# Latent attention's scores taken by pairs of heads, with two buffers for the turned weights

### Which function is being tuned?

```python
def mla_mixer(h, cos, sin, w_in, g_q, w_q_up, g_kv, w_kv_up, w_out):
    ...
    scale = (MLA_NOPE + MLA_ROPE) ** -0.5          # 128 and 64
    def block(args):                               # 4 blocks of 128 queries
        qn_b, qr_b, idx = args
        s = (jnp.einsum('bqhd,bkhd->bhqk', qn_b, k_nope)
             + jnp.einsum('bqhd,bkd->bhqk', qr_b, k_rope)).astype(jnp.float32) * scale
        ...
        p = jax.nn.softmax(jnp.where(mask, s, -jnp.inf), axis=-1)
        return jnp.einsum('bhqk,bkhd->bqhd', p.astype(v.dtype), v)
```

### What does the change do?

Items are renumbered so that two heads alternate: tile 0 of heads 0 and 1, then tile 1 of both, and so on. TensorE issues the scores of two items at once: both plain products, then both rotated ones; the rotated product of the even head reads partitions 0 to 63, that of the odd head partitions 64 to 127. The scores of items i + 2 and i + 3 are issued ahead of turning item i, for even i. There are two `pTt`, one for the even and one for the odd head. The products with the values of a pair of heads come after the first tiles of the next pair. VectorE's and ScalarE's order by item number is as it was.

```diff
+        R.take(2, DC * UNIT)
+        pTt = [pTt, R.take(TT, T)]
...
+        def head_and_tile(i):
+
+            pair, at = divmod(i, 2 * TT)
+            return 2 * pair + at % 2, at // 2
...
-            def scores(i):
-                h, t = divmod(i, TT)
+            def score_pair(i):
+
+                t = head_and_tile(i)[1]
+                n = (t + 1) * P
                 if i >= 4:
-                    need("att_p", i - 3)
-                n = (t + 1) * P
-                r0 = 64 * (h % 2)
-                e.matmul(sbank(i, n), qn[:, h, t * P:(t + 1) * P], kn[:, h, 0:n], start=True, stop=False)
-                mm = e.matmul(sbank(i, n), qr[r0:r0 + 64, h // 2, t * P:(t + 1) * P],
-                              cT6[r0:r0 + 64, 5, 0:n], start=False, stop=True)
-                inc(mm, "att_s")
+                    need("att_p", i - 2)
+                for j in range(2):
+                    h = head_and_tile(i + j)[0]
+                    e.matmul(sbank(i + j, n), qn[:, h, t * P:(t + 1) * P], kn[:, h, 0:n], start=True, stop=False)
+                for j in range(2):
+                    h = head_and_tile(i + j)[0]
+                    mm = e.matmul(sbank(i + j, n), qr[64 * j:64 * j + 64, h // 2, t * P:(t + 1) * P],
+                                  cT6[64 * j:64 * j + 64, 5, 0:n], start=False, stop=True)
+                    inc(mm, "att_s")
...
-            for i in range(3):
-                scores(i)
+            score_pair(0)
             for i in range(ITEMS):
-                if i + 3 < ITEMS:
-                    scores(i + 3)
+                if i % 2 == 0 and i + 2 < ITEMS:
+                    score_pair(i + 2)
                 turn(i)
-                if i and i % TT == 0:
-                    head_out(i // TT - 1)
+                h, t = head_and_tile(i)
+                if h >= 2 and t == 0:
+                    head_out(h - 2)
+            head_out(MLA_H - 2)
             head_out(MLA_H - 1)
...
-                if t == 0 and h:
-                    need("att_o", h)
-                inc(e.activation(pTt[:, 0:t + 1, t * P:(t + 1) * P],
+                if t == 0 and h >= 2:
+                    need("att_o", h - 1)
+                inc(e.activation(pTt[h % 2][:, 0:t + 1, t * P:(t + 1) * P],
...
-                if i > TT and i % TT == 1:
-                    low_out(i // TT - 1)
+                if h >= 2 and t == 1:
+                    low_out(h - 2)
+            low_out(MLA_H - 2)
             low_out(MLA_H - 1)
```

More of the change, by code:

```diff
@@ L1417, in head_out @@
             def head_out(h):
-                need("att_pt", TT * (h + 1))
+                need("att_pt", 2 * TT * (h // 2) + 2 * TT - 1 + h % 2)
                 if h >= 2:
@@ L1423, in head_out @@
                     mm = e.matmul(ps[:, 6 + h % 2, q * P:T], vt[:, q, h * VDIM:(h + 1) * VDIM],
-                                  pTt[:, q, q * P:T], start=(q == 0), stop=(q == TT - 1))
+                                  pTt[h % 2][:, q, q * P:T], start=(q == 0), stop=(q == TT - 1))
                 inc(mm, "att_o")
-            for i in range(3):
-                scores(i)
+            score_pair(0)
             for i in range(ITEMS):
-                if i + 3 < ITEMS:
-                    scores(i + 3)
+                if i % 2 == 0 and i + 2 < ITEMS:
+                    score_pair(i + 2)
                 turn(i)
-                if i and i % TT == 0:
-                    head_out(i // TT - 1)
+                h, t = head_and_tile(i)
+                if h >= 2 and t == 0:
+                    head_out(h - 2)
+            head_out(MLA_H - 2)
             head_out(MLA_H - 1)
@@ L2224, in evac_p @@
             def evac_p(i):
-                h, t = divmod(i, TT)
+                h, t = head_and_tile(i)
                 need("att_t", i + 1)
-                if t == 0 and h:
-                    need("att_o", h)
-                inc(e.activation(pTt[:, 0:t + 1, t * P:(t + 1) * P],
+                if t == 0 and h >= 2:
+                    need("att_o", h - 1)
+                inc(e.activation(pTt[h % 2][:, 0:t + 1, t * P:(t + 1) * P],
                                  ps[:, 2 + i % 2, 0:(t + 1) * P].rearrange("p (a k) -> p a k", k=P), ACT.Copy), "att_pt")
             def exp_p(i):
-                n = (i % TT + 1) * P
+                n = (head_and_tile(i)[1] + 1) * P
                 need("att_m", i + 1)
@@ L2244, in _ @@
                     exp_p(i + 2)
-                h, t = divmod(i, TT)
+                h, t = head_and_tile(i)
                 evac_p(i)
[L2247 to L2250, removed]
+                if t == 0 and h >= 2:
+                    inc(e.activation(n_hi[:, h - 2, :], ps[:, 6 + h % 2, :], ACT.Copy), "att_oh")
+            for h in range(MLA_H - 2, MLA_H):
+                need("att_o", h + 1)
+                inc(e.activation(n_hi[:, h, :], ps[:, 6 + h % 2, :], ACT.Copy), "att_oh")
             skip(4)
@@ L2934, in peak @@
             def peak(i):
-                t = i % TT
-                n = (t + 1) * P
+                n = (head_and_tile(i)[1] + 1) * P
                 b = sbank(i, T)
```

### Where does the old version spend its time?

The page is one execution under the profiler, slowest core; times in us unless marked ns, Lnnn a source line. Parts: engine busy times, 40 slices in busy tenths (PEclk is TensorE's granted clock), DMA queues, the critical chain, the costliest instruction groups (busy, mean ns, idle before and its releaser), DMA issues.

```text
span 3044.2 us, 26784 instructions
## 1 busy us (share of the span) xinstructions
PE 2669.6 (88%) x9041; PEld 1599.6 (53%) x9041; DVE 1475.5 (48%) x3288; ACT 623.3 (20%) x1309; POOL 1652.1 (54%) x1272
## 2 busy tenths in 40 slices
PE   8995999777777777776888999999999998999999
PEld 7653444332223322223333447678888854678887
DVE  6864656456555566565665443354414534221111
ACT  2221212111112211112222231331110123221100
POOL 5304666666666666666666378145655501156554
PEclk9997999899999899998999999999999998999999
DMA  6347999999999999999999844125436320123332
GB/s 203 111 134 291 372 380 379 370 366 365 377 368 369 373 372 371 376 362 352 368 385 373 322 144 147 42 93 174 150 102 211 121 68 28 42 84 97 96 108 84
DMA packets 325193, 725.19 MB, mean 238 GB/s; under 512 B 24868, under 2 KB 187602, under 8 KB 325090
## 3 DMA queue, kind: packets, MB, share of 16 engines
q0 software_dynamic: 150720, 549.52, 47.4%
q1 hardware_dynamic: 136930, 136.64, 14.1%
q10 hardware_dynamic: 37440, 37.75, 3.9%
HBM read 721.74 MB, written 2.10 MB: 238 GB/s over the span
## 4 chain that ended last, share of the span: by engine, by line
PE 62%; POOL 12%; issue 8%; DMA 7%; another core or an unknown queue 5%; DVE 5%; ACT 1%; SPq 0%; POOLq 0%; ACTq 0%; DVEq 0%
PE ps L993 11%; PE ps L699 10%; PE ps L695 10%; PE ps L691 10%; POOL arena L1573 9%; PE ps L957 3%; DMA arena<-in_expert_u_dram,arena 3%; POOL work L1573 2%; DVE arena L2646 2%; DMA arena<-in_expert_v_dram,arena 2%; PE ps L648 2%; PE ps L1258 2%; PE ps L906 1%; PE ps L637 1%
## 5 line engine op out<-in xcount | busy, mean ns | idle before, releaser
L2646 DVE CUSTOM_DVE_ANT_0 arena<-arena,ps 128x1024 f32<-128x1024 f32 x508 | 614.6, 1216 | 328.6 <-DMA arena<-in_expert_u_dram,arena 217.3
L993 PE MATMUL ps<-arena 128*128 128x512 f32 x1208 | 596.7, 623 | 159.8 <-DMA arena<-in_expert_v_dram,arena 72.8
L1573 POOL DMA_INDIRECT arena<-in_expert_u_dram,arena x508 | 477.8, 941 | 261.9 <-issue 143.3
L993 PE MATMUL ps<-work,arena 128*128 128x512 f32 x816 | 404.0, 624 | 107.2 <-issue 65.0
L993 PEld LDWEIGHTS ps<-arena 128*128 128x128 f32 x1208 | 223.9, 196 | 500.5 <-issue 313.3
L1573 POOL DMA_INDIRECT arena<-in_expert_v_dram,arena x308 | 291.5, 946 | 166.1 <-issue 81.5
L993 PEld LDWEIGHTS ps<-work,arena 128*128 128x128 f32 x816 | 150.9, 195 | 336.5 <-issue 222.3
L1546 POOL TENSOR_TENSOR wlo<-wring,whi_f 128x2048 fp32r<-128x2048 f32 (+1 forms) x60 | 302.9, 5048 | 22.5 <-DVE n_lo L2769 11.9
L1540 POOL TENSOR_SCALAR whi_f<-wring 128x2048 fp32r<-128x2048 f32 (+1 forms) x60 | 125.5, 2092 | 288.7 <-DMA wring<-in_ffn_w_in_dram 170.4
L1573 POOL DMA_INDIRECT work<-in_expert_v_dram,arena x204 | 192.4, 943 | 124.7 <-issue 55.0
L695 PE MATMUL ps<-n_hi,wlo 128*128 128x512 f32 x1024 | 255.3, 391 | 1.5 <-POOL wlo L1546 1.4
(11 more groups left out here) (395 smaller groups left out, 3491.2 us busy)
## 6 DMA issues: line engine op xcount, KB each, us to landing
wring<-in_ffn_w_in_dram SPq DMA_DIRECT2D x44, 1024.0 KB
arena<-in_ada_w_dram ACTq DMA_DIRECT2D x24, 1024.0 KB, 5.4
wring<-in_ffn_w_out_dram SPq DMA_DIRECT2D x16, 1408.0 KB
wring<-in_gla_w_in_dram SPq DMA_DIRECT2D x12, 1024.0 KB
arena<-in_ada_w_dram POOLq DMA_DIRECT2D x12, 1024.0 KB, 6.0
work<-in_ada_w_dram ACTq DMA_DIRECT2D x12, 1024.0 KB, 5.3
wring<-in_w_in_dram SPq DMA_DIRECT2D x9, 1024.0 KB
wring<-in_w_q_dram SPq DMA_DIRECT2D x8, 1024.0 KB
```

The lines of the kernel that those rows point to most:

```text
L993: mm = e.matmul(ps[:, 6 + q, :], diag[:, k, :], slot_of(row_)[:, q * 512:(q + 1) * 512], start=first, stop=last)
L1573: e.indirect_dma_start(slot_of(row_), None, expert_u if kind == "u" else expert_v, bass.IndirectOffsetOnAxis(ap=idx_flat[:, n * TOPK + k:n ...
L2646: inc(e.tensor_tensor_reduce(slot_of(row_), slot_of(row_), ps[:, 4:6, :].rearrange("p a k -> p (a k)"), 1.0, 0.0, ALU.mult, ALU.add, dots[ ...
```

### How long did it take before?

| what | value |
|---|---|
| median of three runs | 3048.09 us |
| the profiled execution's own time | 3045.85 us |
| its span | 3044.2 us |
| TensorE matmul busy in the span | 2669.6 us (88%) |
| VectorE busy | 1475.5 us (48%) |
| ScalarE busy | 623.3 us (20%) |
| GpSimd busy | 1652.1 us (54%) |

### What was predicted before the run?

TensorE was taken to bound the attention. A pair: 18.0 - 2.9 + 7.1 = 22.2 us against 18.9, about 3.2 more for three pairs; minus 1 first pair, minus 2 tail: plus 7, giving 3055 us, range 3045 to 3068.

### Did it help?

The kernel needs nearly the same time, 0.36% more.

The kernel became slower: 3060.49 us against 3048.09 us (medians of 35 runs each), a ratio of 1.0036 with a 95% interval of 1.0024 to 1.0049, or about 11 us (7 to 15).

What follows compares the result with a forecast made beforehand.

Steps and rivals of the forecast that it cites:

- The waits: In the attention, TensorE's turnings wait for VectorE's peak and scaling: 7.1 us added to a pair of heads.
- The first term: Ahead of the first head's turnings: a round trip of 0.9 to 1.3 us by length, 4.4 us for a pair's four tiles.
- the second: Ahead of the second head's turnings: another peak and scaling, partner's turning covering at most half a microsecond; some 2.7 us more.
- What side by side saves: Paired rotated products on TensorE save 2.9 of a pair's 18.0 busy us, 11.7 us in all, but under the wait.
- A lower clock: More idle on TensorE could lower its clock and make it slower still; no size given.
- the forecast's own two terms: Per pair of heads on TensorE: 2.9 us saved by side-by-side products, 7.1 us added by waits.
- The forecast's 7 us: Attention's net loss: 3.2 us more for each of three steady pairs, minus 1 for the first pair, minus 2 for the tail.
- The other side: Peaks and scalings early enough that TensorE never waits: 11.7 us and 0.44 us a head saved, 3034 us; faster by over 0.3%: 0.08.

### Why was the prediction right, and where its sum was off?

**The main cause.** The change lost time because it took away the lead of the scores over the turning. VectorE's program finds the peak of item i + 2 before it scales item i, and TensorE now makes the scores of item i + 2 immediately before it turns item i; so each first turning of a pair waits for a peak and a scaling, and the second often for another. In a steady pair of heads (24.07 us, where two heads took 18.93) TensorE is idle for 6.30 us where it was idle for 0.89. With nothing but VectorE's order altered, so that both items are scaled before the next peaks, the same kernel came to 0.9942 of the time before, with the attention at 76.66 us instead of 102.33; with nothing but the lead cut by one item in the kernel before, its attention went from 94.28 to 129.65 us.

**The direction and the size.** The forecast was 3055 us with a range of 3045 to 3068, a chance of 0.50 for a time within 0.3% and of 0.42 for slower by more than that; measured were 3060.49 us and a ratio of 1.0036, just beyond the 0.3%. The attention was forecast 7 us longer and is 8.05 us longer in the profile.

**The waits.** The forecast put the waits of a pair at 4.4 us ahead of the turnings of its first head (four tiles) and 2.7 us ahead of those of its second, from one stretch before the change in which the way from the end of a score to scaled weights took 1.21 us. Measured were 0.92 + 1.12 + 1.43 + 0.99 = 4.46 us and 1.24 + 0.60 = 1.84 us. The first term is right, the second too large: at the longest tile no second wait shows. There the turnings of both heads run at half the clock, eight of them in 1.97 us without a break; that this hides the wait is inferred, not tried.

**What side by side saves, and where it went.** Two rotated products of the longest tile take 1.13 us, one alone took 1.12. The forecast was a saving of 2.9 us a pair; TensorE's busy time for a pair at the full clock fell from 18.04 to 14.67 us, by 3.37, read from the kernel with VectorE's order altered. That this would be lost under the wait was right: with each rotated product put back behind its own plain one, a pair of heads at the full clock took 20.87 us: TensorE was busy for 4.15 us more than those 14.67 and idle for 4.25 us less than the 6.30 of the change. The Trainium skill's page "TensorE: Matmul & The Clock Gate", Part 3, says that matmuls on different row groups of the array run concurrently; the trace agrees, with 1.13 us for two products.

**The step that failed: the clock.** A lower clock was named as a risk and was not in the sum. It came in every pair of heads. In one steady pair 7 us ran at a granted clock of 0.51, and TensorE was busy for 17.77 us, where the same TensorE program with the clock up was busy for 14.67: 3.10 us more. About 2.7 of these are the clock by rows of the same work: a turning with a plain and a rotated product took 2.49 us at 0.50 and 1.41 at 1.00, and eight turnings with a plain product took 3.47 us at 0.53 and, in the kernel with filled waits, 1.83 at 1.00. The rest was not traced to a row. A pair is thus 18.93 - 3.37 + 5.41 + 3.10 = 24.07 us, where 22.2 was forecast; with the forecast's own two terms alone, as measured, it would have been 18.04 - 3.37 + 6.30 = 20.97. When the waits were filled with extra turnings of the identity, the clock stayed at 1.00, a pair took 21.84 us and the attention 96.06, 6.27 us less. The Trainium skill's page "TensorE: Matmul & The Clock Gate", section "A second HAM failure mode: psum-queue depth-cycling", tells of frequent short idle times between groups of matmuls that make the clock go back and forth; this trace agrees, with no wait in the steady pair longer than 1.43 us. The kernel before with a shorter lead shows that such waits need not do it: there the clock stayed at 1.00 for 61 us with a wait of 1.04 to 1.26 us ahead of every turning.

**Why the total was near all the same.** By luck in part: errors cancelled. The forecast's 7 us were 1 less for the first pair of heads, 3.2 more for each of three steady pairs and 2 less for the tail. Measured, from one turning of an even head's first tile to the next, were: up to the turning of head 2's first tile, 29.62 us against 34.36 before (-4.74, since before has already multiplied head 0 with its values there, at a granted clock of 0.53, and the change has not); the two steady pairs up to head 6, 48.05 against 37.86 (+10.19); the rest, 24.66 against 22.06 (+2.60, since the change still has four heads to multiply with their values there, and before has three). The sum is 8.05. Taken over these parts the forecast had -1, +6.4 and +1.2.

**The other side.** The case against was that the peaks and scalings might come early enough for TensorE never to wait, for 3034 us (its own terms, 11.7 us and 0.44 us for each of eight heads, add up to 3033). The prediction held VectorE's order against it, and rightly: with that order alone altered, TensorE was idle for 1.10 us in a pair instead of 6.30, and the kernel came out faster than before.

**What stays open.** The measured difference is 11 us (7 to 15), the attention's 8.05 lies within; whether the change costs anything elsewhere was not settled, since the start of the attention scatters over 23 us between the profiles. Open is also what decides when the clock falls: in the one trace with filled waits it stayed up, yet another kernel with more idle time kept it up for 61 us.

### What carries over to other kernels?

When one engine's program issues work for later items ahead of finishing the present one, count the lead on both sides of the hand-over: issuing two items at once, but only when they are about to be used, shortens it, and the consumer's order (peak first, scaling second) then turns the missing item into a wait on every round. Here a saving of 3.37 us a pair became a loss of 5.14; with the consumer's order made to fit, a pair took 3.16 us less than before. Waits on TensorE are to be priced with the clock that they may cost, not by their length alone; and that price is uncertain: here the clock fell in every pair of the change, in one pair and not in the next with the rotated products put back, and only after 61 us in the kernel before with a shorter lead.

### What did the runs show of the hardware?

- The clock can fall after nothing but short waits. In the change it fell to 0.51 about 2576 us, after waits of 1.12, 1.24, 1.43 and 0.60 us, and was back at 1.00 at 2583. With these waits filled by turnings of the identity it stayed at 1.00 from 2549 to 2630 us.
- Other stretches with much idle time kept it. In the kernel before with the shorter lead, TensorE was idle for 4.5 of every 13.73 us, in waits of up to 1.26 us, and the clock stayed at 1.00 from 2567 to 2628 us; after one wait of 1.39 us among the same it was 0.51 from 2631 to 2641. With each rotated product behind its plain one, one pair fell to 0.52 for 10.65 us, and the next, with waits of 0.87, 0.85 and 0.16 us like those before the fall, did not.
- Two float32 products on partitions 0 to 63 and 64 to 127, issued one behind the other into different banks, take the time of one, although each shows as two MATMUL instructions: the next instruction starts 1.06 us after the pair of products (2570.01 to 2571.07), as it did after a single one (2565.23 to 2566.29 before).
